# Three column tiles of the input projection ahead of the second half of the scale, with x loaded earlier and turned in one go

## What was changed

The first slice of work on TensorE is put in another order. x is loaded between the two native groups instead of behind six quarters; its five squares are shared between ScalarE and VectorE, and so is the scaling by the root. All eight slices of x are turned in one go, four copied out by ScalarE and four by VectorE, and the last two native quarters follow behind. Quarter 0 of the projection moves ahead of the second half of the scale and is multiplied into three of its four column tiles; the second half of the scale (quarters 5 to 8, of which 8 has a place of its own in hT) and then the rest of group 0 follow. The parameters are turned earlier.

```diff
+ACT_SQUARES = (4, 0, 2)
+DVE_SQUARES = (1, 3)
+def item(n):
+    if 4 <= n < 12:
+        return ("z", 0, 0) if n == 4 else ("a", 3, n - 5) if n < 9 else ("z", 0, n - 8)
+    return ITEMS[n // 4] + (n % 4,)
+def z_number(g, q):
+    return 4 * Z_AT[g] + q if g else (4, 9, 10, 11)[q]
...
+        def split_place(n):
+            if n == 8:
+                return hT_hi[:, 6:8, 0:COLS], hT_lo[:, 6:8, 0:COLS]
+            return w_hi[:, split_slot(n), :], w_lo[:, split_slot(n), :]
...
-            for h in range(6):
+            for h in range(4):
                 native(h)
             sp.dma_start(x_in[0:ND, 4, :], x_sample.rearrange("b t d -> (b t) d")).then_inc(x_landed[4], 16)
             for i in range(NP // P):
                 sp.dma_start(x_in[:, i, :], x_prompt[0, i * P:(i + 1) * P, :]).then_inc(x_landed[i], 16)
-            for h in range(6, 4 * G_NAT):
+            for h in range(4, 4 * G_NAT):
                 native(h)
...
+            def turn_sampled():
                 for k in range(KD):
-                    t = pe.transpose(ps[:, 0, 256 + 8 * k:264 + 8 * k], x_in[0:ND, 4, k * P:(k + 1) * P], ident[0:ND, 0:ND])
+                    t = pe.transpose(ps[:, 7, 8 * k:8 * k + 8], x_in[0:ND, 4, k * P:(k + 1) * P], ident[0:ND, 0:ND])
...
             pe.wait_ge(turned_out, 1)
-            for h in range(6):
+            for h in range(4):
                 native_quarter(h)
-            head_running(28)
+            turn_params()
+            head_running(12)
+            for h in range(4, 6):
+                native_quarter(h)
+            pe.wait_ge(xn_ready, NTILE)
+            for k in range(KD):
+                if k >= 4:
+                    pe.wait_ge(xT_out, k - 3)
+                turn_x(k, k % 4)
+            turn_sampled()
             for h in range(6, 4 * G_NAT):
                 native_quarter(h)
-            pe.wait_ge(xn_ready, NTILE)
-            for k in range(4):
-                turn_x(k, k)
             pe.wait_ge(cT_split, 2)
-            ada_quarter(0, 4)
-            ada_quarter(1, 4)
-            for k in range(4, KD):
-                pe.wait_ge(xT_out, k - 3)
-                turn_x(k, k - 4)
-            ada_quarter(2, 4)
-            ada_quarter(3, 4)
-            pe.wait_ge(xT_out, KD)
-            turn_params()
-            ada_quarter(4, 7)
-            ada_quarter(5, 7)
+            for n in range(4):
+                ada_quarter(n, 4)
             pe.wait_ge(fold_ready, 1)
             for g in range(3):
-                t = turn_mod(g, 0, 36 * g)
+                t = turn_mod(g, 6, 36 * g)
             t.then_inc(modT_done, 1)
-            ada_quarter(6, 7)
-            ada_quarter(7, 7)
-            def z_quarter(g, q):
-                n = 4 * Z_AT[g] + q
+            def z_quarter(g, q, units=range(4)):
+                n = z_number(g, q)
                 pe.wait_ge(lo_done, n + 1)
                 hi, lo = split_weights(n, 2)
-                for m in range(4):
+                for m in units:
                     ms = slice(m * P, (m + 1) * P)
                     if q == 0:
                         pe.wait_ge(set_free[m], g + 1)
-                        if m == 2 and g == 0:
-                            turn_mod(3, 6, 0).then_inc(modT_done, 1)
-                        elif m == 2 and ITEMS[n // 4 - 1][0] == "a":
+                        if g == 0 and m == 0:
+                            pe.wait_ge(scaleT_ready, 1)
+                        elif m == 2 and g and ITEMS[n // 4 - 1][0] == "a":
                             pe.wait_ge(mod_ready, ITEMS[n // 4 - 1][1] - G_NAT + 1)
                         elif m == 3 and g == 0:
...
                     if q == 3 and m < 3:
                         mm.then_inc(z_done, 1)
-                mm.then_inc(quarter_used, 1)
-            for i in range(G_HEAD - G_NAT, len(ITEMS)):
+                if 3 in units:
+                    mm.then_inc(quarter_used, 1)
+            z_quarter(0, 0, (0, 1, 2))
+            for n in range(5, 9):
+                ada_quarter(n, 6)
+            z_quarter(0, 1, (0, 1))
+            turn_mod(3, 7, 0).then_inc(modT_done, 1)
+            z_quarter(0, 1, (2,))
+            z_quarter(0, 0, (3,))
+            z_quarter(0, 1, (3,))
+            z_quarter(0, 2)
+            z_quarter(0, 3)
+            for i in range(G_HEAD - G_NAT + 1, len(ITEMS)):
...
-            for n, i in enumerate((4, 0, 1, 2, 3)):
+            for i, junk in zip(ACT_SQUARES, (square_junk, conf_raw.rearrange("p a b -> p (a b)"), later_junk)):
                 act.wait_ge(x_landed[i], 16)
-                if n:
-                    act.wait_ge(ssq_ready, n)
-                act.activation(square_junk[0:rows(i), :], x_in[0:rows(i), i, :], ACT.Square, accum_out=sums[0:rows(i), 0, i:i + 1]).then_inc(ssq_ready, 1)
+                act.activation(junk[0:rows(i), :], x_in[0:rows(i), i, :], ACT.Square, accum_out=sums[0:rows(i), 0, i:i + 1]).then_inc(ssq_ready, 1)
             act.wait_ge(ms_ready, 1)
             act.activation(sums[:, 2, 0:NTILE], sums[:, 1, 0:NTILE], ACT.Sqrt).then_inc(root_ready, 1)
+            act.wait_ge(rstd_ready, 1)
+            for t in (3, 4):
+                act.activation(x_in[0:rows(t), t, :], x_in[0:rows(t), t, :], ACT.Copy, scale=sums[0:rows(t), 3, t:t + 1]).then_inc(xn_ready, 1)
...
-            hi(0)
-            hi(1)
             for k in range(4):
                 turned_x(k)
+            hi(0)
             native_out(1)
-            hi(2)
-            hi(3)
-            for k in range(4, KD):
-                turned_x(k)
-            hi(4)
-            hi(5)
+            for n in range(1, 6):
+                hi(n)
+            act.wait_ge(xT_out, 4)
+            input_sampled(0)
+            input_prompt(0)
+            input_prompt(1)
             hi(6)
             hi(7)
-            act.wait_ge(xT_out, KD)
-            input_sampled(0)
-            input_prompt(0)
-            hi(8)
-            input_prompt(1)
+            act.wait_ge(xT_late, 4)
             input_prompt(2)
             input_prompt(3)
+            hi(8)
             hi(9)
             input_sampled(1)
             for k in range(4, KD):
                 input_prompt(k)
-            hi(10)
-            hi(11)
-            for n in range(N_HEAD + 4, N_HEAD + 7):
+            for n in range(10, N_HEAD + 7):
                 hi(n)
...
+            def turned_x_late(k):
+                dve.wait_ge(xT_done, k + 1)
+                dve.tensor_copy(xnT[:, k, :], ps[:, k % 4, :]).then_inc(xT_late, 1)
+            for i, junk in zip(DVE_SQUARES, (xnT[:, 0:2, :], xnT[:, 2:4, :])):
+                dve.wait_ge(x_landed[i], 16)
+                dve.scalar_tensor_tensor(junk.rearrange("p a b -> p (a b)"), x_in[:, i, :], 1.0, x_in[:, i, :], ALU.mult, ALU.mult,
+                                         accum_out=sums[:, 0, i:i + 1]).then_inc(ssq_ready, 1)
             mean_squares()
             norm_root()
-            for t in range(NTILE):
+            for t in range(3):
                 dve.tensor_scalar(x_in[0:rows(t), t, :], x_in[0:rows(t), t, :], sums[0:rows(t), 3, t:t + 1], None, ALU.mult).then_inc(xn_ready, 1)
-            for n in range(5):
+            params_out()
+            for k in range(4, KD):
+                turned_x_late(k)
+            for n in range(4):
                 lo(n)
-            params_out()
+            sampled_out()
             mod_group(2)
-            lo(5)
-            lo(6)
-            lo(7)
+            lo(4)
             scale_out(0)
             sampled_input(0)
             prompt_sum(0)
             sampled_rest(0)
             prompt_rest(0)
-            lo(8)
             prompt_sum(1)
             prompt_rest(1)
+            for n in range(5, 8):
+                lo(n)
+            prompt_sum(2)
+            prompt_rest(2)
+            lo(8)
+            lo(9)
+            prompt_sum(3)
+            prompt_rest(3)
             mod_group(3)
-            for k in range(2, 4):
-                prompt_sum(k)
-                prompt_rest(k)
-            lo(9)
             scale_out(1)
             sampled_input(1)
             prompt_sum(4)
             sampled_rest(1)
             prompt_rest(4)
-            for k in range(5, KD):
+            prompt_sum(5)
+            prompt_rest(5)
+            lo(10)
+            for k in range(6, KD):
                 prompt_sum(k)
                 prompt_rest(k)
-            lo(10)
             lo(11)
             lo(N_HEAD + 4)
             lo(N_HEAD + 5)
```

More of the change, by code:

```diff
@@ L200, in trunk_step @@
         square_junk = carve(region_a, 8192, D)
+        later_junk = carve(region_a, 6144, D)
         params = carve(region_a, 9216, W)[0:N_PARAM]
@@ L307, in trunk_step @@
         xT_out = sem("xT_out")
+        xT_late = sem("xT_late")
+        rstd_ready = sem("rstd_ready")
         hT_sum = sem("hT_sum")
@@ L461, in quarter @@
             def quarter(n):
-                kind, g = ITEMS[n // 4]
-                k = 2 * (n % 4)
+                kind, g, q = item(n)
```

(58 more changed lines are left out.)

## What the kernel has to compute

```python
mod = silu(c) @ w_ada + b_ada                    # 1024 x 6144
sh1, s1, g1, sh2, s2, g2 = split(mod, 6)
h = rmsnorm(x, norm1_g) * (1 + s1) + sh1         # 512 prompt rows + 8 sampled rows
z = h @ w_in                                     # 1024 x 6144
...                                              # convolution, pooling and short convolution branches
x = x + g1 * (m @ w_o)
h = rmsnorm(x, norm2_g) * (1 + s2) + sh2
x = x + g2 * moe(h)                              # 16 experts, top 2 of one group
y = rmsnorm(x, final_g)
```

## Where the time went without the edit

| What | Value |
|---|---|
| time, median of 3 runs | 896.11 us (895.53 to 896.65) |
| profiled execution | 892.98 us, span 890.9 us |
| TensorE (PE) busy | 825.6 us, 93% |
| VectorE (DVE) busy | 691.8 us, 78% |
| ScalarE (ACT) busy | 472.9 us, 53% |
| chain that ended last, by engine | PE 82%, DVE 10%, DMA 3%, issue 2%, ACT 2% |
| `lo` of a quarter (line 1452, w_lo from raw), mean | 1223 ns |
| `hi` of a quarter (line 1039, w_hi from raw), mean | 1056 ns |

### Its profile

The page is one execution under the profiler, slowest core; times in us unless marked ns, Lnnn a source line. Parts: engine busy times, 40 slices in busy tenths (PEclk is TensorE's granted clock), DMA queues, the critical chain, the costliest instruction groups (busy, mean ns, idle before and its releaser), DMA issues.

```text
span 890.9 us, 15017 instructions
## 1 busy us (share of the span) xinstructions
PE 825.6 (93%) x5095; PEld 708.4 (80%) x5095; DVE 691.8 (78%) x942; ACT 472.9 (53%) x556; POOL 50.0 (6%) x58
## 2 busy tenths in 40 slices
PE   7799999999999999999999989999999999999800
PEld 2499999999889999899677868888888888888600
DVE  1772657799777997599348888999999989998648
ACT  4642444233443221632223368888888888888532
POOL 0002000000000000230000000001000100010040
PEclk9999999999999999999999899999999999999965
DMA  9868535545454431123831299968978899999352
GB/s 332 272 199 317 170 96 163 168 130 157 164 166 142 149 119 48 55 82 121 256 139 72 96 349 348 401 262 308 382 307 308 323 399 400 397 397 401 155 215 96
DMA packets 91106, 201.82 MB, mean 227 GB/s; under 512 B 8775, under 2 KB 13383, under 8 KB 91028
## 3 DMA queue, kind: packets, MB, share of 16 engines
q1 hardware_dynamic: 78795, 165.29, 52.5%
q0 software_dynamic: 4960, 17.89, 5.6%
q10 hardware_dynamic: 7307, 18.03, 5.5%
HBM read 183.00 MB, written 18.91 MB: 227 GB/s over the span
## 4 chain that ended last, share of the span: by engine, by line
PE 82%; DVE 10%; DMA 3%; issue 2%; ACT 2%; SPq 1%; ACTq 0%; POOL 0%; POOLq 0%; DVEq 0%
PE ps L748 31%; PE ps L599 13%; PE ps L601 13%; PE ps L600 13%; PE ps L828 3%; PE ps L934 2%; DVE w_lo L1452 2%; DMA region_a<-in_x_prompt_dram 2%; PE ps L780 2%; PE ps L627 1%; PE ps L628 1%; ACT w_hi L1039 1%; DMA region_b<-h_rows,slot_idx 1%; PE ps L972 1%; DVE region_b L1987 1%
## 5 line engine op out<-in xcount | busy, mean ns | idle before, releaser
L1452 DVE TENSOR_TENSOR w_lo<-raw,w_hi 128x1024 fp32r<-128x1024 f32 x210 | 251.2, 1223 | 99.6 <-ACT w_hi L1039 96.7
L1039 ACT ACTIVATE w_hi<-raw 128x1024 fp32r<-128x1024 f32 x210 | 215.8, 1056 | 201.6 <-PE ps L748 151.7
L599 PE MATMUL ps<-w_hi,hT_hi 128*128 128x512 f32 (+1 forms) x512 | 206.1, 403 | 4.8 <-DVE hT_lo L1452 3.9
L601 PE MATMUL ps<-w_hi,hT_lo 128*128 128x512 f32 (+1 forms) x512 | 203.3, 397 | 0.0
L600 PE MATMUL ps<-w_lo,hT_hi 128*128 128x512 f32 (+1 forms) x512 | 202.9, 396 | 0.0
L748 PE MATMUL ps<-hT_hi,w_hi 128*128 128x260 f32 x768 | 156.6, 285 | 2.7 <-DVE w_lo L1452 2.5
L748 PE MATMUL ps<-hT_hi,w_lo 128*128 128x260 f32 x768 | 154.8, 283 | 0.0
L748 PE MATMUL ps<-hT_lo,w_hi 128*128 128x260 f32 x768 | 154.7, 283 | 0.0
L748 PEld LDWEIGHTS ps<-hT_hi,w_hi 128*128 128x128 f32 x768 | 118.8, 189 | 6.7 <-DVE w_lo L1452 6.2
L748 PEld LDWEIGHTS ps<-hT_lo,w_hi 128*128 128x128 f32 x768 | 119.2, 189 | 0.0
L748 PEld LDWEIGHTS ps<-hT_hi,w_lo 128*128 128x128 f32 x768 | 118.7, 189 | 0.0
(11 more groups left out here) (297 smaller groups left out, 783.6 us busy)
## 6 DMA issues: line engine op xcount, KB each, us to landing
raw<-in_exp_w_dram SPq DMA_DIRECT2D x96, 512.0 KB
region_a<-in_exp_w_dram SPq DMA_DIRECT2D x80, 512.0 KB
raw<-in_w_in_dram SPq DMA_DIRECT2D x48, 512.0 KB
raw<-in_w_ada_dram SPq DMA_DIRECT2D x38, 512.0 KB
expert_rows<-region_b ACTq DMA_DIRECT2D x18, 512.0 KB, 6.4
region_b<-in_exp_w_dram SPq DMA_DIRECT2D x16, 512.0 KB
region_b<-in_w_ada_dram SPq DMA_DIRECT2D x9, 512.0 KB, 10.2
expert_rows<-region_a POOLq DMA_DIRECT2D x8, 512.0 KB, 8.4
```

The source lines that it names most:

```text
L599: pe.matmul(out, pairs[0], moving[0], start=start, stop=False)
L601: return pe.matmul(out, pairs[1], moving[0], start=False, stop=stop)
L1039: act.activation(w_hi[:, split_slot(n), :], place, ACT.Copy).then_inc(hi_done, 1)
L1452: return dve.tensor_tensor(out, whole, first.bitcast(F32), ALU.subtract)
```

## Timing with the edit

New time over old: 1.0067, so slower.

The changed kernel takes 899.67 us (median of 20 runs, 895.8 to 905.15); the kernel before took 894.11 us in its 20 runs beside it. The ratio is 1.0067 (95% interval 1.0055 to 1.008): about 6 us slower. The profiled execution took 901.42 us, span 899.3 us.

The account below looks back on a forecast made before the run. It took TensorE's finish of projection group 0 as the bound: a start 3.5 us earlier, nearly spent on waits for VectorE, leaving 0 to 1 us. It predicted 895.3 us, range 892.3 to 898.2.

Parts of the forecast that it names:

- no change as the likeliest case: Whole kernel: time within 0.2% of before, chance 0.46; faster by over 0.2% had 0.33.
- the strongest way to a slower kernel: Projection on TensorE: new waits open gaps that bring half clock back, about 3 us lost, 899 us; slower had 0.21.
- the 60 matmuls behind the four quarters of the scale: Group 0 of the projection: the matmuls that half clock was to slow if new waits opened gaps, about 3 us lost.
- 96 matmuls are done at 59 to 60 us: Group 0 of the projection on TensorE: matmuls finished by then, against 59.8 us before, so the gain is nearly spent.
- the waits in front of quarter 1: TensorE, with 36 matmuls and four scale quarters to do, waits for VectorE's splits, slices and scale around 50 to 53 us.
- The start: First matmul of the projection: near 41.7 us instead of 45.17 us, 3.5 us gained.
- the forecast 22.7 us: Turning of x: begins near 22.7 us instead of 26.55 us, with scaling shared by two engines.
- the last two native quarters would take the early x back: Behind the turning of x: these quarters, 1.89 us each, and ScalarE's waiting high parts cost most of the early gain.

## Review

### Why the prediction was wrong

- **The outcome.** The prediction gave 895.3 us, no change as the likeliest case, and slower a chance of 0.21. The change is about 6 us slower, 899.67 against 894.11 us. New waits with half clock behind them had been named as the strongest way to a slower kernel, at 899 us. That number came close by luck. Its reason was half clock under the 60 matmuls behind the four quarters of the scale, and these ran at full speed, 0.12 us each. (At the 0.21 us of half clock all 60 would have lost 5.4 us, not 3.) The half clock came before them, under 36 matmuls, and after them, under 16, and the longest new wait came after them.

- **The main cause: the splits of the later quarters came too late for the new order.** Splitting quarters 9, 10 and 11 (quarters 1, 2 and 3 of group 0 of the projection) in the idle time ahead of the second half of the scale, and nothing else, brought the changed kernel from 899.67 to 894.15 us (1.001 of before, 0.9989 to 1.0032). Putting the old order back, with the early x kept, gave 894.76 us (1.0008). Issuing the small transfers of ScalarE's queue earlier, alone, gave 900.53 us. How much each of the three splits carries was not tested apart.

- **Why the order made them late.** What covers the way from the second half of the scale to the split of quarter 10 is matmuls that need neither the new slices (4 to 7 of h, which take the second half of the scale) nor that split. That way took 7.4 us before (the scale's turning ended at 51.17 us, the split at 58.6 us) and 6.3 us after (60.96 to 67.2 us): nearly the same. But before, 72 matmuls stood behind the turning, 8.6 us at 0.12 us. The change had spent three column tiles of quarter 0 and two of quarter 1 ahead of it; 36 matmuls were left, 4.3 us, and TensorE idled 1.85 us. That the cover is what decides is read from these rows; the runs show that moving the splits helps. Quarter 9 had a wait of its own: ScalarE waited until six quarters were used where the fifth frees its place. It idled 5.13 us there, and 3.97 us in the run that splits earlier and waits for five.

- **The step of the prediction that failed** is its sum for the matmuls done behind the new start: "96 matmuls are done at 59 to 60 us", as before, so that the gain would only be spent. In the profile these 96 ended at 65.4 us, and the next began at 67.27 us. The sum counted the waits in front of quarter 1, but had them over at 50 to 53 us where the last ended at 57.55 us; it stopped before the split of quarter 2, whose wait of 1.85 us it put at nothing; and it took the matmuls at full speed.

- **Where the stretch went.** From the first matmul of the projection to the end of groups 0 and 1 the kernel before needed 49.40 us, the changed one 60.37 us. Four quarters of the scale moved in: 16 matmuls of 0.23 us, 3.7 us (with the splits and the transfers both early the stretch was 53.24 us, 3.84 us above before). The waits for splits, slices and the copy out (ScalarE's first copy of group 0 out of PSUM) are 4.0 us (0.62 + 0.20 + 1.85 + 1.3), against 0.2 us. At half clock the first 36 matmuls took 7.21 us, 2.9 us more than at 0.12 us each, and 16 more behind the idle time at 67 us lost 1.5 us; before, 18 took 3.83 us and so lost 1.7 us. Together this is some 10.2 of the 10.97 us.

- **The start was overrated.** It was forecast at 41.7 us, 3.5 us ahead of before; the changed kernel's profile has 44.83 us. The clock has a part in that: native quarters 4 and 5, just ahead of the turning of x, took 5.30 us in the changed kernel's profile, and the turning then began at 24.73 us instead of the forecast 22.7 us. In three profiles of the new front and order in which they took 3.61 us the turning began at 23.0 to 23.2 us and the projection at 42.27 to 43.38 us, still 0.6 to 1.7 us later than forecast. That the last two native quarters would take the early x back was right, and the runs went further: with all native quarters ahead of the turning and x behind six of them again, the start came at 42.48 us, about as early as with x moved forward.

- **The clock was named as a danger and left out of the sum.** From 40 to 50 us the granted clock was 0.67 of full speed, and matmuls took 0.21 us instead of 0.12 us, after 3.1 us of idle time ahead of the projection; from 60 to 70 us it was 0.89, with the 0.21 us of the lower level (1.2 GHz) again behind 1.85 us of idle time. The Trainium skill, "TensorE: Matmul & The Clock Gate", section "HAM oscillation — how this bites in real kernels", describes a kernel whose waits for data bring the lower clock back each time, so that the next piece starts slow. By that section a wait costs time twice, and the trace agrees in part: behind the 1.85 us of idle time at 67 us another 1.5 us were lost, but in the kernel with all native quarters ahead of the turning 48 matmuls took 6.07 us behind the same wait (1.80 us), and the granted clock from 60 to 70 us was 1.00. That kernel was no faster for it, 899.29 us; its wait for the copy out was 1.7 us longer in that profile. The clock ahead of the projection is not the main cause either: with TensorE kept running through that idle time the first matmuls went at full speed and the kernel still took 898.15 us (1.0055 of before).

- **What stays open.** The profiled stretch lost 10.63 us up to the end of group 1, the profiled spans differ by 8.4 us and the medians by 5.6 us. From the end of group 1 to the loop of the experts the eight profiles took 446.1 to 448.9 us, the changed kernel the least; why was not tried. So the end of group 1 in one profile does not give the time: with the splits alone earlier it came 3.77 us later than before, and the median time was that of before within its interval.

### What to carry to other kernels

Before work is moved ahead of a dependency, count what it covered where it stood: matmuls that need no new data are the cover for the next chain of scale, slice and split, and they can be spent once. When the order on one engine changes, the queues of the engines that feed it need the new order too; here the split of quarter 10 stood behind four high parts of h on an engine that had idled 5.13 and 6.90 us just before. An earlier start is worth only as much as the waits behind it leave of it.

### What the runs showed of the hardware

- The same instructions ran at different clocks from execution to execution. Native quarters 4 and 5, from 19.5 us on, took 5.30 us in two profiles (the changed kernel, and the one with only ScalarE's seven small transfers issued earlier; granted clock 0.83 and 0.84 from 20 to 30 us) and 3.61 us in four others with the same instructions up to there (1.00). The idle time ahead of them does not sort them: 2.22 and 2.40 us in the slow ones, 1.81, 2.10, 2.17 and 2.52 us in the fast ones.

```profile
19.61 5.30 PE L698 MATMUL ps<-region_b,small 128*16 128x512 f32 x8 [2.40 <-DMA region_b<-in_w_ada_dram]
```

```profile
19.54 3.61 PE L698 MATMUL ps<-region_b,small 128*16 128x512 f32 x8 [2.52 <-DMA region_b<-in_w_ada_dram]
```

The first row is from the kernel with only the seven transfers issued earlier, the second from the one with the splits of quarters 9 to 11 and the transfers both earlier.

- A small transfer can hold ScalarE's queue for long: the first of the two spread over all partitions took 2.38 us to issue in the changed kernel, at 76.01 us, and 0.60 us at 62.11 us in the kernel with the splits and the transfers both earlier. Over the eight profiles it took 0.59 to 0.66 us in four and 1.57 to 3.07 us in the other four; what decides this was not tested.
